# Alternating the large and the small expert job of a mixture layer, with four banks for y and one bank for gathers and returns

## The edit

The 22 iterations of a pair of jobs no longer run as eleven large and eleven small ones: they follow the string TURNS, three large, then small and large in turn, and three small at the end. As both jobs are now under way at once, the large one sums y in banks 4 and 5 and the small one in 6 and 7. Bank 3 alone serves the gathers (in three parts), the transposes to put and the returns. The gate of a token is carried into the order of the job's rows by a one-column matmul (gcol) and multiplied into y when y is split; the two jobs of a pair are returned together, in four groups of four matmuls that sum both jobs, and added to mixed by a plain addition. The diagonal matrix for the last gate is made by GpSimd and no longer by VectorE, and two more units of weights are requested ahead of the loop. The diff, cut:

```diff
+TURNS = "bbbsbsbsbsbsbsbsbsbsss"
+assert len(TURNS) == ITERS and TURNS.count("b") == TURNS.count("s") == NJ
+LAST_BIG, FIRST_SMALL = TURNS.rindex("b"), TURNS.index("s")
...
-        yh, _ = place("yh", [P, D], F32R, at=at_v)
-        yl, _ = place("yl", [P, D], F32R, at=at_v + 4096)
+        yh = [place(f"yh{b}", [P, D], F32R, at=a)[0] for b, a in enumerate((at_v, at_adaw))]
+        yl = [place(f"yl{b}", [P, D], F32R, at=a + 4096)[0] for b, a in enumerate((at_v, at_adaw))]
...
+        pick = [place(f"pick{b}", [P, NT, P], at=at_pad + 1024 * b)[0] for b in range(2)]
+        put, _ = place("put", [P, 2, NT * P], F32R, at=at_pad + 2048)
...
         def is_big(it):
-            return it % ITERS < NJ
+            return TURNS[it % ITERS] == "b"
+
+        def part_of(it):
+
+            return TURNS[:it % ITERS].count(TURNS[it % ITERS])
 
         def seen(it, m):
 
-            return NJ * m + it // ITERS * NJ + it % NJ + 1
+            return NJ * m + it // ITERS * NJ + part_of(it) + 1
...
                 for s in range(ITERS):
-                    if not last or s + 2 < ITERS:
-                        it = s + 2
-                        load_moe(unit_a(s), m, e[it // NJ], 0, it % NJ)
-                        load_moe(unit_b(s), m, e[it // NJ], 1, it % NJ)
-                    load_moe(unit_d(s, last), m, e[s // NJ], 2, s % NJ)
+                    load_moe(unit_d(s, last), m, big if is_big(s) else small, 2, part_of(s))
+                    it = s + 3
+                    if it < ITERS or not last:
+                        e = after if it >= ITERS else big if is_big(it) else small
+                        load_moe(unit_a(s + 1), m, e, 0, part_of(it))
+                        load_moe(unit_b(s + 1), m, e, 1, part_of(it))
...
+            pool.wait_ge(mod_done, SEG + G2 + 1)
+            pool.tensor_tensor(diag[:], ident[:].unsqueeze(1).broadcast_to([P, KD, P]), mod[:, SEG + G2].unsqueeze(2).broadcast_to([P, KD, P]), ALU.mult).then_inc(diag_done, 1)
+            pool.memset(mixed[:], 0.0).then_inc(mixed_clear, 1)
+            pool.memset(put[:].bitcast(F32), 0.0)
+            pool.memset(gcol[:], 0.0).then_inc(put_cleared, 1)
+            pool.memset(yh[0][:].bitcast(F32), 0.0).then_inc(yl_big, 1)
+            pool.memset(yl[0][:].bitcast(F32), 0.0).then_inc(yl_big, 1)
...
+            def rows_in(q, part, bank):
+
+                act.wait_ge(gather_ps, 3 * q + part + 1)
+                if part < 2:
+                    ins = act.activation(jobh[:, 4 * part:4 * part + 4].rearrange("p k n -> p (k n)"), B[bank][:], ACT.Copy)
                 else:
-                    ins = act.activation(jobs[:, :, 0:HALF], B[6][:].rearrange("p (k n) -> p k n", k=KD), ACT.Copy)
+                    ins = act.activation(jobs[:, :, 0:HALF], B[bank][:].rearrange("p (k n) -> p k n", k=KD), ACT.Copy)
                 ins.then_inc(jobh_done, 1)
 
-            def job_out(job, done):
+            def take_put(m, b):
+
+                act.wait_ge(put_ps, 2 * m + b + 1)
+                act.activation(put[:, b], B[3][:, 0:NT * P], ACT.Copy)
+                act.activation(gcol[:, b:b + 1], B[3][:, NT * P:NT * P + 1], ACT.Copy).then_inc(put_done, 1)
+
+            def rows_out(b, done):
 
                 act.wait_ge(gemm_done, done)
-                act.wait_ge(scat_done, 2 * job + 3)
                 for half in range(2):
-                    act.activation(yh[:, half * 512:half * 512 + 512], B[4 + half][:], ACT.Copy).then_inc(yh_done, 1)
+                    act.activation(yh[b][:, half * 512:half * 512 + 512], B[4 + 2 * b + half][:], ACT.Copy, scale=gcol[:, b:b + 1]).then_inc((yh_big, yh_small)[b], 1)
...
-                    if s == NJ:
-                        job_out(2 * m, unit_d(NJ - 1, last) + 1 + UNITS * m)
+                        rows_out(1, moe0 + 4 + UNITS * m)
+                    if s == LAST_BIG + 1:
+                        rows_out(0, unit_d(LAST_BIG, last) + 1 + UNITS * m)
+                    if s == LAST_BIG - 1 and not last:
+                        act.wait_ge(gemm_done, unit_b(LAST_BIG - 2) + 1 + UNITS * m)
+                        rows_in(m + 1, 0, 3)
                     hi_moe(unit_d(s, last), m)
                     if not last or s + 3 < ITERS:
                         hi_moe(unit_a(s + 1), m)
                     if follows:
                         second_step(s + 1, m)
-                    if s == 4:
-                        job_in(2 * m + 1, False)
-                    if s == 15 and not last:
-                        job_in(2 * m + 2, True)
-
-            job_in(0, True)
+                    if s in (7, 8):
+                        take_put(m, s - 7)
+                    if not last:
+                        if s == LAST_BIG:
+                            rows_in(m + 1, 1, 3)
+                        if s == 20:
+                            rows_in(m + 1, 2, 3)
...
-            def gather(job, big):
-
-                pe.wait_ge(pick_done, job + 1)
-                if isinstance(job, int):
-                    pe.wait_ge(hn_done, 4)
-                else:
-                    pe.wait_ge(scat_done, 2 * job + 1)
-                    pe.wait_ge(jobl_done, job)
-                for k in range(KD):
-                    ps = B[6 + k // 4][:, k % 4 * P:k % 4 * P + P] if big else B[6][:, k * HALF:k * HALF + HALF]
+            def gather(q, part, bank):
+
+                b = part // 2
+                pe.wait_ge(pick_done, 2 * q + b + 1)
+                for k in range(4 * part, 4 * part + 4) if part < 2 else range(KD):
+                    ps = B[bank][:, k % 4 * P:k % 4 * P + P] if part < 2 else B[bank][:, k * HALF:k * HALF + HALF]
                     for t in range(NT):
-                        pe.matmul(ps, xn[:, t, k * P:k * P + P], pick[:, t, 0:P if big else HALF], start=(t == 0), stop=(t == NT - 1), skip_group_check=True)
+                        ins = pe.matmul(ps, xn[:, t, k * P:k * P + P], pick[b][:, t, 0:P if part < 2 else HALF], start=(t == 0), stop=(t == NT - 1), skip_group_check=True)
+                ins.then_inc(gather_ps, 1)
+
+            def make_put(q, b, bank):
+
+                pe.wait_ge(pick_done, 2 * q + b + 1)
                 for t in range(NT):
-                    ins = pe.transpose(B[3][:, t * P:t * P + P], pick[:, t], ident[:])
-                ins.then_inc(gather_ps, 1)
-
-            def scatter(job, big, t, ended=False):
-
-                if t == 0:
-                    pe.wait_ge(yl_done, 2 * job + 4)
-                    pe.wait_ge(jobl_done, job + (1 if ended else 2))
-                pe.wait_ge(scat_done, 2 * job + t + 3)
-                for half in range(2):
-                    for n, w in enumerate((yh, yl)):
-                        ins = pe.matmul(B[6 + half][:], put[0 if big else 1][:, t], w[:, half * 512:half * 512 + 512], start=(n == 0), stop=(n == 1), skip_group_check=True)
+                    pe.transpose(B[bank][:, t * P:t * P + P], pick[b][:, t], ident[:])
+                for t in range(NT):
+                    ins = pe.matmul(B[bank][:, NT * P:NT * P + 1], pick[b][:, t], cur[:, b, 2 + t:3 + t], start=(t == 0), stop=(t == NT - 1), skip_group_check=True)
+                ins.then_inc(put_ps, 1)
+
+            def scatter(m, g, bank):
+
+                t, half = divmod(g, 2)
+                for n, (b, w) in enumerate(((0, yh), (0, yl), (1, yh), (1, yl))):
+                    ins = pe.matmul(B[bank][:], put[:, b, t * P:t * P + P], w[b][:, half * 512:half * 512 + 512], start=(n == 0), stop=(n == 3), skip_group_check=True)
                 ins.then_inc(scat_ps, 1)
...
-                start, last = it % NJ == 0, it % NJ == NJ - 1
+                start, last = part_of(it) == 0, part_of(it) == NJ - 1
                 if start:
-                    pe.wait_ge(yl_done, 4 * m + (2 if is_big(it) else 4))
+                    pe.wait_ge(yl_big if is_big(it) else yl_small, 2 * m + 2)
...
-                        ps, wh_, wl_ = B[4 + half][:], h[:, kk, half * 512:half * 512 + 512], l[:, kk, half * 512:half * 512 + 512]
+                        ps, wh_, wl_ = B[(4 if is_big(it) else 6) + half][:], h[:, kk, half * 512:half * 512 + 512], l[:, kk, half * 512:half * 512 + 512]
...
-                    if s == 4:
-                        gather(2 * m + 1, False)
-                    if s == 15 and not last:
-                        gather(2 * m + 2, True)
+                    if not last:
+                        if s == LAST_BIG - 2:
+                            pe.wait_ge(put_done, 2 * m + 2)
+                            gather(m + 1, 0, 3)
+                        if s == LAST_BIG:
+                            pe.wait_ge(jobl_done, 3 * m + 4)
+                            gather(m + 1, 1, 3)
+                        if s == 20:
+                            pe.wait_ge(jobl_done, 3 * m + 5)
+                            gather(m + 1, 2, 3)
+                    if s == 7:
+                        pe.wait_ge(scat_done, 4 * m + 4)
+                        pe.wait_ge(gates_ready, m + 1)
```

(133 more changed lines are left out.)

88 lines of the change are left out of this document (45 added, 43 removed).

## What the kernel has to compute

```python
def swiglu(h, w_gate, w_up, w_down):
    return (jax.nn.silu(h @ w_gate) * (h @ w_up)) @ w_down     # D_FF = 2816

def moe_swiglu(h, router_w, router_b, w_gate, w_up, w_down):
    logits = (h @ router_w + router_b).astype(jnp.float32)
    top_vals, top_idx = lax.top_k(logits, TOP_K)               # TOP_K = 2
    probs = jax.nn.softmax(top_vals, axis=-1)
    gates = jnp.sum(jax.nn.one_hot(top_idx, N_EXPERTS, dtype=probs.dtype) * probs[..., None], axis=-2)
    out = jnp.zeros(h.shape, jnp.float32)
    for e in range(N_EXPERTS):
        out = out + gates[..., e:e + 1] * swiglu(h, w_gate[e], w_up[e], w_down[e])
    return out.astype(h.dtype)
# then x = x + (1 + g2) * out, and rms_norm(x) * final_norm_w
```

## Baseline

| | before |
|---|---|
| device time, median of 3 | 1534.72 us (1532.95 to 1536.79) |
| the profiled execution | 1533.22 us, span 1531.1 us |
| TensorE busy | 1412.7 us (92%) |
| VectorE busy | 1242.5 us (81%) |
| ScalarE busy | 954.0 us (62%) |
| GpSimd busy | 69.8 us (5%) |
| granted TensorE clock, mean | 0.975 |
| mean rate of the DMAs | 279 GB/s |

### One profiled run, no edit

How to read it: one execution, slowest core, us unless ns; L and a number is a source line. 1 busy time by engine, 2 the same in 40 slices (tenths; PEclk the granted TensorE clock), 3 DMA queues, 4 the chain that set the end, 5 groups by cost and what they waited for, 6 DMA issues and landing times.

```text
span 1531.1 us, 21967 instructions
## 1 busy us (share of the span) xinstructions
PE 1412.7 (92%) x8056; PEld 1201.3 (78%) x8062; DVE 1242.5 (81%) x1292; ACT 954.0 (62%) x949; POOL 69.8 (5%) x63
## 2 busy tenths in 40 slices
PE   2998999999999998989899999999999999999994
PEld 2997878799996997977678777787768877778773
DVE  6798578866667787575798999889998899998996
ACT  2575663433333575564466877668786687766884
POOL 0004210000000004210100000000000000000000
PEclk9899999999999998999999999999999999999997
DMA  9557225677773737223298999899998999998992
GB/s 362 226 215 292 95 108 177 237 268 292 287 276 143 296 115 302 91 77 124 104 351 343 368 382 411 327 344 376 369 413 314 343 370 376 418 345 336 378 412 87
DMA packets 69477, 426.79 MB, mean 279 GB/s; under 512 B 9432, under 2 KB 12048, under 8 KB 23184
## 3 DMA queue, kind: packets, MB, share of 16 engines
q1 hardware_dynamic: 69392, 425.60, 71.8%
HBM read 424.53 MB, written 1.05 MB: 278 GB/s over the span
## 4 chain that ended last, share of the span: by engine, by line
PE 62%; DVE 20%; issue 9%; ACT 6%; DMA 2%; POOL 0%; DVEq 0%; SPq 0%; ACTq 0%
PE bank L766 16%; PE bank L768 16%; PE bank L767 16%; DVE wl L1649 9%; ACT wh L697 3%; PE bank L1089 2%; PE bank L1114 2%; ACT wh L513 2%; PE bank L1115 2%; DMA raw<-in_ada_first 2%; DVE acc L1221 1%; DVE wl L1209 1%; PE bank L835 1%; PE bank L1137 1%; DVE mixed L1643 1%
## 5 line engine op out<-in xcount | busy, mean ns | idle before, releaser
L1649 DVE TENSOR_TENSOR wl<-raw,wh 128x2048 fp32r<-128x2048 f32 x261 | 592.9, 2289 | 55.7 <-ACT wh L697 54.4
L697 ACT ACTIVATE wh<-raw 128x2048 fp32r<-128x2048 f32 x261 | 494.4, 1912 | 71.1 <-PE bank L768 70.5
L1209 DVE TENSOR_TENSOR wl<-raw,wh 128x2048 fp32r<-128x2048 f32 x92 | 211.5, 2301 | 123.2 <-ACT wh L513 123.2
L513 ACT ACTIVATE wh<-raw 128x2048 fp32r<-128x2048 f32 x92 | 175.7, 1913 | 131.4 <-DMA raw<-in_dense_units 53.6
L766 PE MATMUL bank<-wh,hTh 128*128 128x256 f32 x608 | 175.0, 288 | 2.0 <-DVE hTl L1240 2.0
L768 PE MATMUL bank<-wh,hTl 128*128 128x256 f32 x608 | 172.1, 283 | 0.0
L767 PE MATMUL bank<-wl,hTh 128*128 128x256 f32 x608 | 172.1, 283 | 0.0
L766 PE MATMUL bank<-wh,jobh 128*128 128x512 f32 x352 | 144.3, 410 | 10.8 <-issue 6.3
L1114 PE MATMUL bank<-wh,jobs 128*128 128x512 f32 x352 | 144.8, 411 | 9.1 <-DVE wl L1649 7.6
L767 PE MATMUL bank<-wl,jobh 128*128 128x512 f32 x352 | 139.7, 397 | 0.0
L768 PE MATMUL bank<-wh,jobl 128*128 128x512 f32 x352 | 139.7, 397 | 0.0
(11 more groups left out here) (311 smaller groups left out, 2566.9 us busy)
## 6 DMA issues: line engine op xcount, KB each, us to landing
raw<-in_moe_units SPq DMA_DIRECT2D x264, 1024.0 KB, 6.9
raw<-in_win_units SPq DMA_DIRECT2D x40, 1024.0 KB, 8.4
adaw<-in_ada_w SPq DMA_DIRECT2D x80, 512.0 KB, 5.2
raw<-in_dense_units SPq DMA_DIRECT2D x33, 1024.0 KB, 9.6
raw<-in_wout_units SPq DMA_DIRECT2D x16, 1024.0 KB, 4.8
raw<-in_ada_first SPq DMA_DIRECT2D x8, 1024.0 KB, 13.2
x<-in_x SPq DMA_DIRECT2D x2, 512.0 KB, 8.1
wsraw<-in_gmlp_ws SPq DMA_DIRECT2D x2, 512.0 KB, 9.9
```

The source lines that it names most:

```text
L513: act.activation(pair_of(n)[0], raw[:, slot(n)], ACT.Copy).then_inc(hi_done, 1)
L697: act.activation(pair_of(n)[0], raw[:, slot(n)], ACT.Copy).then_inc(hi_done, 1)
L1209: dve.tensor_tensor(l, raw[:, slot(n)], h.bitcast(F32), ALU.subtract).then_inc(split_done, 1)
L1649: dve.tensor_tensor(l, raw[:, slot(n)], h.bitcast(F32), ALU.subtract).then_inc(split_done, 1)
```

## On the chip

Run time stayed within half a per cent, up by 0.36%.

The changed kernel takes 1541.2 us (median of 11 runs, 1537.77 to 1542.74), the kernel before 1535.2 us (11 runs on the same chips): a ratio of 1.0036, 95% interval 1.0025 to 1.0046. The forecast was 1513 us.

A forecast was written before the change was run, and what follows sets the result against it. Alternation was to let TensorE's mean of 2.689 us a unit set the pace: 1534.7 us less 20 for alternating and 2 before the loop gives 1513 us, range 1500 to 1530.

The forecast's parts named there:

- The limits of the two jobs: Before the change: large jobs have TensorE busy 20 of 20 us, VectorE 17.89; small jobs VectorE 19.88, TensorE 18.00.
- Alternation lets each engine work through at its mean: In the pairs: TensorE's 2.689 us a unit replaces 2.814, winning at most 33 us; about 60%, 20 us, expected.
- The matrix moved to GpSimd and the earlier split give about 2 us before the loop: Ahead of the loop: GpSimd making the matrix and the earlier split together save about 2 us.
- The waits for gathers within the same iteration would go: In the pairs: ScalarE takes rows an iteration later, so its 13.1 us of gather waits are part of the gain.
- The end stays as long: After the last matmul: the last group of y is still split, returned and added, so no time changes there.
- The way to a slower time that was named, four hand-overs of the returns through one bank: Iterations 2 to 6 of each pair: 16 hand-overs at 1.9 us cost 30 us, ending near 1543; chance of slower 0.07.

## Looking back

### Why the prediction was wrong

The kernel got 6 us slower, 1541.2 against 1535.2 us, where 1513 us were forecast. Two things are behind it. The gain of 20 us from alternating large and small iterations did not come, because ScalarE and VectorE need 4.3 us one behind the other to fill a pair of split buffers, and the three pairs let TensorE bridge only the 3.9 us that two short units take it; with each unit (1 MB of expert weights) split in two halves, which shortens that chain, the same kernel took 1520.1 us. And the entrance to the expert stage, which was taken for a gain of 2 us, lost instead; with two repairs of the order of work there, and nothing else, the kernel took 1533.7 us.

**The limits of the two jobs: right.** In a large job TensorE was busy all 20 of 20 us and in a small one VectorE 19.88. After the change, in a mixed stretch, both are under full (19.52 and 18.53 of 20 us).

**"Alternation lets each engine work through at its mean": this step failed.** The forecast divided TensorE's busy time by the number of units, 2.689 us each, and took it for the pace that alternation could reach, where 2.814 us were measured. After the change the pace was 2.826 us (230 units in the same 650 us), and TensorE's busy time had not stayed 2.689 us either: it was 627.28 / 230 = 2.727 us. Part of that is work that the change adds: the records of the one-column matmuls that bring the gates into order cover 4.0 us in the four pairs. Nor is the recorded busy time a floor: from 1050 to 1066 us, as long as one large and one small iteration, TensorE is recorded busy 15.58 us, and with the halves told below these two took 15.3 us in all. The main reason is another. The work of an engine can be averaged over a large and a small iteration only if enough finished units lie between the engines to carry it over the small one, and here three pairs of split buffers lie between them. The timeline of the changed kernel shows one round of that:

```profile
1060.41 3.73 ACT L716 ACTIVATE wh<-raw 128x2048 fp32r<-128x2048 f32 x2 [0.38 <-PE bank L796]
...
1062.37 4.49 DVE L1692 TENSOR_TENSOR wl<-raw,wh 128x2048 fp32r<-128x2048 f32 x2
...
1064.71 0.50 PE L1173 MATMUL bank<-wh,mth 128*128 128x512 f32 x1 [0.36 <-DVE wl L1692]
...
1069.97 1.91 ACT L716 ACTIVATE wh<-raw 128x2048 fp32r<-128x2048 f32 x1 [1.22 <-PE bank L796]
...
1071.92 2.29 DVE L1692 TENSOR_TENSOR wl<-raw,wh 128x2048 fp32r<-128x2048 f32 x1 [0.33 <-ACT wh L716]
```

(L716 is ScalarE's copy to the high part wh, L1692 VectorE's subtraction for the rest wl, L1173 a down matmul of a small iteration.) At 1060.41 TensorE is done with a unit and its buffers are free. ScalarE, idle until then, writes the new wh, VectorE starts on wl at 1062.37 when that is done, and TensorE, which has had two short units to work on meanwhile, stands idle 0.36 us until wl is there at 1064.71: 4.3 us in series. In the large iteration behind it, it is the other way round: ScalarE stands idle 1.22 us and VectorE 0.33 us for want of a free pair. So a small iteration could not be run at TensorE's pace and a large one could not be used to get ahead. A large and a small iteration took 16.0 us together alternated, and 15.5 to 15.8 us as they were.

That this is the cause was shown by shortening the chain alone. With each unit split in two halves, so that VectorE starts when ScalarE is halfway, the same alternated kernel took 1520.1 us, 19 to 21 us less, though each unit costs VectorE 0.07 us more; the pair of iterations went from 16.0 to 15.3 us, all of it in the small one (6.4 to 5.7), and VectorE's waits for ScalarE's part fell from 54.3 to 17.0 us. ScalarE's waits for gate products, the other thing that could have held up the splits, stayed at 60.1 us (62.3 before), so the gain did not come from them. The same halves in the kernel before made it 5 us slower. And with the alternation alone undone, all else of the change kept, the kernel took 1539.9 us: alternating was worth nothing as built. The Trainium skill says in "Perfetto Trace Analysis", section "Optimizing Scalar/DVE Operations", that if the two engines "aren't saturated, but are causing bubbles on other engines, breaking up instructions may allow work to be completed sooner". Both kernels here agree with that, each on its side of the condition: the halves won where VectorE was busy 18.53 of 20 us in a mixed stretch, and lost in the kernel whose small jobs kept it busy 19.88 of 20. That the alternated kernel with halves came out near the 20 us that were forecast is chance: the forecast had no such chain in it. A fourth pair of buffers, which would test the cause from the other side, was not tried.

**"The matrix moved to GpSimd and the earlier split give about 2 us before the loop": the sign was wrong, and repairs here win the 6 us back.** Two costs were not seen: one of the matrix, and one of a gather moved ahead of the loop, which had no term in the sum. While GpSimd made the matrix (1.90 us) and then cleared mixed, VectorE's normalisation of the second tile took 2.98 us where it had taken 0.92, in the chain to the router (4.95 us in the profiles of four other kernels with this order). With GpSimd's new work put off until VectorE was through, it took 1.13 us and the kernel 1537.9 us, about 3 us less (ratios 1.0018 and 1.0036, whose intervals just touch). And the gather of the first small rows, 3.7 us of TensorE's time, now stands ahead of the loop and behind the matmuls of the fourth unit; ScalarE waited 6.81 us and VectorE 4.71 us for it, both with splits still to make. In the two traces the way into the expert stage got 7.2 us longer (53.5 to 60.7 us); 3.7 us of that come back, as the last pair no longer holds such a gather, and the standing still does not. With the gather moved ahead of those matmuls the kernel took 1538.6 us (an interval that overlaps that of the changed kernel), and with both repairs 1533.7 us, at the level of the kernel before (ratio 0.9989, 0.9978 to 1.0001); beside the repair of GpSimd's work alone, on the same chip, moving the gather won 4.2 us. The earlier split was not seen to be part of the loss: with it put back where it was, the kernel took 1540.6 us. Not all of the loss arises there: in the two traces 1.9 us of it stand there before the expert stage, of unknown cause, and 1.4 us behind its last matmul.

On the first of the two, the Trainium skill states in "SBUF — State Buffer", section "Who interferes with whom", that VectorE and GpSimd share a pair of SBUF ports which one of them holds for a whole instruction while the other fully blocks, and that a tensor_scalar can be an instruction of the kind that needs it. The trace agrees: the normalisation is a tensor_scalar, it started at 732.88, when GpSimd was in its tensor_tensor, and ended at 735.86, 1.0 us after the end of the memset that followed, at 734.85; alone it takes 0.75 us. By these times VectorE was held not for the one instruction that was running, which ended at 733.12, but over at least one more behind it.

**The waits for gathers within the same iteration would go: half right.** ScalarE had waited 13.1 us for them from 850 to 1500 us; 8.8 us were left, 7.0 for the small rows and 1.8 for the second part of the large rows, as both are still taken in the iteration of their gather.

**The end stays as long: off by up to 2.4 us.** From the start of the last split to the end it was 22.7 us and is 25.1 us in the profiled execution; in the other runs with the new end it was between 22.9 and 25.2 us. TensorE now has 16 matmuls of returns there in place of 8, at a mean granted clock of 0.52, so mostly on the lower of its two levels, 1.2 GHz, where such a matmul is recorded with 0.63 us in place of 0.39; in the 11 us before, from 1505 to 1516, it had been busy 5.63 us, as it waited for the last units:

```profile
1516.00:1526.00 10.00, 7.68 (x20) 5.57 (x19) 3.20 (x5) 2.75 (x4) 0.00 (x0) 0.52 0.00 0
```

**The way to a slower time that was named, four hand-overs of the returns through one bank: did not happen.** From 850 to 1500 us no wait of VectorE for a return is listed. That the measured 1541.2 us came near the 1543 us named for this case is chance.

### What to carry to other kernels

The mean of an engine's busy time over two kinds of work is a pace only if the buffers between the engines can hold what the fast kind must borrow from the slow one; with a ring of n buffers, compare the chain from "buffer free" to "buffer full again" (4.3 us here) with the work of the n - 1 units in between, for the shortest units (3.9 us for two here), before counting on it. If that chain is the limit, cutting its instructions in two can win what reordering can't, and the same cut costs time where the engines are full. An instruction moved to an idle engine, or a gather moved ahead of a loop, is free only if nothing on the critical path runs beside it or queues behind it; look at the neighbours in the timeline.

### What the runs showed of the hardware that was not expected

A VectorE tensor_scalar of 128x1024 float32 took 0.75 us alone, and 2.98 us (two profiles) or 4.95 us (four) beside GpSimd's tensor_tensor and memsets: one order of instructions, two times. VectorE's split of 2,048 elements is recorded with 2.29 us and its halves with 1.22 us each, but back to back a whole one starts every 2.20 us and a half every 1.135 us: halving costs VectorE 0.07 us per unit, not the 0.15 us that the recorded durations add up to.
